# A hybrid decoder block on eight cores: the state-space stage's order around its ring of waits, split real and imaginary tables, and a gated unit with two places

## The chip, the cores and the metric

The kernel runs on the 8 cores of one Trainium2 chip. The metric is the device time of one execution in microseconds (us), that of the slowest core; the number quoted is the median of the runs. Each core computes 1024 of the 2048 positions of one of four sequences, with no exchange between cores. A core has five engines that run their own queues of instructions and meet only at semaphores: TensorE (PE, matmuls; PEld its weight loads), VectorE (DVE), ScalarE (ACT), GpSimd (POOL) and SyncE (SP, which here only issues transfers). POOL and SP issue DMA transfers, which 16 DMA engines carry out.

## The reference, cut to what matters

One layer: adaptive norm, a projection, two mixers side by side (a diagonal state-space mixer and dilated attention), an output projection, a SwiGLU channel mixer and a last norm.

```python
mod = (silu(c) @ w_mod + b_mod)              # six rows of 2048: sh1, sc1, gt1, sh2, sc2, gt2
h = rmsnorm(x, g_mix) * (1 + sc1) + sh1
u, q, k, v = split(h @ w_in)
# state space: 64 groups of 16 channels, 64 complex states each
abar, bbar = discretize(a, b, dt)
state[t] = abar * state[t-1] + bbar @ u[t]
y = real(c @ state) + d * u
vg = gelu(y)
y_ssm = vg * sigmoid(vg @ w_glu + b_glu)     # the gated unit
x = x + gt1 * (concat(rmsnorm(y_ssm), rmsnorm(y_att)) @ w_out)
x = x + gt2 * ((silu(h2 @ w_gate) * (h2 @ w_up)) @ w_down)
```

## The kernel before

Six stages run one after the other, and at the end of each all engines meet (`stage_end`): norm and projection setup (`h_`), attention (`a_`), state space (`m_`), gated unit (`g_`), output projection with the second norm (`o_`), feed-forward (`f_`).

**The state-space stage** goes over 8 channel tiles `ct` of 128 channels (8 groups of 16). Time is cut into 16-step blocks, so that the recurrence becomes matmuls with tables. For a tile:
- POOL (`products`, L854) multiplies powers of the transition with B (parts 0 and 1) and with C (parts 2 and 3): four products a part, into one of two sets of buffers `mul`. It may write a set when VectorE has summed the part before last in it (`m_add`).
- VectorE (`sums`) turns each part's four products into real and imaginary tables: `GAb` from parts 0 and 1 (L1033, L1034), `CAst` from parts 2 and 3 (L1042, L1043). `CAst` holds the real part in partitions 0 to 63 and the imaginary one in 64 to 127, for each of 8 groups, so a sum is written as four instructions on 64 partitions. There is one `CAst`: its next sums wait for `y_all` of the tile before (`m_y`).
- TensorE transposes `GAb` (`g_turn`, L1144; ScalarE copies the result to `G`), multiplies `CAst` with B (`lags`, L1155; ScalarE and VectorE copy the result to `Kb`, four banks of two groups in turn over two PSUM banks), and SP writes `Kb` eight times, shifted, into `T01` (`t_in`, L808).
- The input `u` of the tile: TensorE projects it (`u_proj`, L1124, four chunks of 16 matmuls, PSUM banks 0 and 1), ScalarE copies it to `uT`, SP stores `uT` to memory (`ud`, L793) and, when that has landed, reads it back in another order into `Ush` (L798, eight transfers). `v_in` (L1167) multiplies `Ush` with `G`.
- VectorE (`scan`, L1069 to L1096) rotates and scans the result and writes the states `Xst`; `y_all` (L1179 to L1183) adds `T01` x `Ush` and `CAst` x `Xst`; ScalarE applies the gelu, and SP stores `vgsh` (L816).
- **A lodger:** the last four modulation rows (`w_mod`, 4 MB in memory for each of eight pieces, 2 MB in `wbig`) are computed on the side: `mod_load` by POOL (L167), `mod_products` by TensorE into bank 0 (L173), `mod_row` by VectorE (L181), `mod_store` and `mod_bias` by SP. `mod_load` of a piece waits until the products of the piece before are done (`g_mm`), since there is one `wbig`.

The order is written out by hand. TensorE: `u_proj(0)`, `g_turn(0)`, `lags(0)`, then for each tile `v_in(ct)`, `u_proj(ct+1)`, `mod_products(8+ct)`, `y_all(ct)`, `g_turn(ct+1)`, `lags(ct+1)`. POOL: `products(ct)`, the load of `wu` for `ct+2`, `mod_load(9+ct)`. VectorE: `scan(ct)`, `tables(ct+1)`, `sums(ct+1)`, `lag0(ct+1)`, `mod_row(8+ct)`.

**The gated unit** multiplies `vgT` (the stored `vgsh`, read back by SP, L1211) with `wgl` (`w_glu`, loaded by POOL at the start of the stage, L1214). For each of 8 row tiles `jt` and two halves `hc`: 8 matmuls (L1266) into PSUM bank `hc`, a sigmoid by ScalarE into the one tile `gte` (L1235), the gating by VectorE into the one tile `osm` (L1253); then for the whole `jt` ScalarE squares `osm` into `ysel` (L1239) and scales it into `yT` (L1240), and POOL adds the squares up (L1226). POOL also issues here the loads of the four quarters of `w_out` (L1219), the first of them into `wbig`.

**The output stage** takes `w_out`'s quarter `dc` for product `n = 4 tt + dc` (L1467); its first products are scaled by VectorE (L1404), which waits for the rows that SP loads at the start of the stage (L1313, L1314). POOL issues the first feed-forward weights (L1304).

## Time and profile before

| what | value |
|---|---|
| median of 3 runs | 2577.18 us (2565.38 to 2734.74) |
| the profiled execution | 2563.12 us; span of its slowest core 2561.5 us |
| spans of the eight cores | 2537.2 to 2561.5 us, mean granted clock 0.847 to 0.852 |
| busy, share of the span | PE 72%, DVE 34%, ACT 24%, POOL 21% |
| chain that ended last | PE 52%, DVE 14%, DMA 9%, issue 8%, ACT 7%, POOL 6% |
| state-space stage | about 921 to 1373 us |
| gated unit | about 1373 to 1451 us |
| output stage | about 1451 to 1614 us |
| feed-forward | 1614 us to the end, TensorE busy for nearly all of it |

Times in the rows count from the first instruction of the span. A row of the timeline has start, length, engine, line, what is written from what, the shape and the count, and in brackets the idle time before it with what ended it. Busy time of one engine that lies beside another's wait is no cost; the chain of waits tells which work stood in line.

### The profile page before, as it was taken

To read this page: it belongs to the slowest core of one execution; us is meant where nothing else is said; L and a number is where in the kernel's file an instruction comes from. 1 tells how busy PE (TensorE), PEld (TensorE's weight loads), DVE (VectorE), ACT (ScalarE), POOL (GpSimd) and SP (SyncE) were. 2 spreads that over 40 slices of the span, in tenths; PEclk is the share of its full clock that TensorE was granted. 3 is DMA by queue.
4 is the path that set the end of the run, shared out by engine and by line. 5 is a ranking of instruction groups with operands and counts; after the bars stand their busy time and mean duration, and the time that the engine had idled before them with its cause. 6 is when DMAs were issued, how large, how long until landed. Compare 5 with 4: busy or idle time off the path is not lost.

```text
span 2561.5 us, 27921 instructions; the slowest of 8 cores (2537.2 to 2561.5 us)
## 1 busy us (share of the span) xinstructions
PE 1835.1 (72%) x10000; PEld 876.1 (34%) x10000; DVE 866.8 (34%) x1307; ACT 602.2 (24%) x1003; POOL 531.3 (21%) x487
## 2 busy tenths in 40 slices
PE   2221158778878743545543688899999999999998
PEld 0111123444434421222221243344444444344433
DVE  0034455656046636566562266110011001000013
ACT  0023322555235522222221333100000000000012
POOL 0000001222022213453451343100001000104430
PEclk8655579888989876767766899899999999999989
DMA  9932153312067472465556992946546544375535
GB/s 157 163 90 99 66 82 56 41 18 26 9 103 112 71 97 35 84 106 83 86 97 112 188 204 83 140 66 89 76 66 85 80 66 107 87 111 92 82 58 132
DMA packets 291799, 230.67 MB, mean 90 GB/s; under 512 B 90544, under 2 KB 273328, under 8 KB 287184
## 3 DMA queue, kind: packets, MB, share of 16 engines
q0 software_dynamic: 226544, 146.81, 41.7%
q1 hardware_dynamic: 65120, 82.08, 12.1%
q8 instruction: 82, 1.34, 0.2%
q14 instruction: 53, 0.43, 0.1%
HBM read 345.61 MB, written 23.10 MB: 144 GB/s over the span
## 4 chain that ended last, share of the span: by engine, by line
PE 52%; DVE 14%; DMA 9%; issue 8%; ACT 7%; POOL 6%; SPq 2%; DVEq 0%; POOLq 0%; ACTq 0%
PE ps L1628 24%; PE ps L1632 11%; DMA wm<-w_mod 5%; PE ps L1124 4%; POOL mul L854 4%; PE ps L629 3%; PE ps L1467 2%; DVE ps L587 2%; POOL spare L421 2%; DVE ps L588 2%; PE ps L639 2%; PE ps L173 1%; DVE yT L271 1%; DVE hb L275 1%; DVE CAst L1042 1%
## 5 line engine op out<-in xcount | busy, mean ns | idle before, releaser
L1628 PE MATMUL ps<-yT,hT 128*128 128x512 bf16 x2816 | 610.5, 380 | 1.5 <-ACTq L141 1.5
L1628 PEld LDWEIGHTS ps<-yT,hT 128*128 128x128 bf16 x2816 | 276.1, 98 | 335.7 <-issue 5.2
L1632 PE MATMUL ps<-yT,actT 128*128 128x512 bf16 x1248 | 279.6, 386 | 11.5 <-DMA yT<-w_down 11.5
L1581 DVE TENSOR_TENSOR actT<-ps,sg 128x512 bf16<-128x512 f32 x88 | 60.9, 692 | 554.1 <-PE ps L1628 554.1
L639 PE MATMUL ps<-hT,wkq 128*128 128x512 bf16 x768 | 184.5, 397 | 11.5 <-DVE spare L562 7.1
L1559 ACT ACTIVATE sg<-ps 128x512 f32<-128x512 f32 x88 | 52.5, 597 | 547.7 <-PE ps L1628 547.7
L1632 PEld LDWEIGHTS ps<-yT,actT 128*128 128x128 bf16 x1248 | 123.1, 99 | 165.8 <-issue 23.1
L1124 PE MATMUL ps<-hT,wu 128*128 128x512 bf16 x512 | 119.7, 397 | 40.8 <-ACT uT L885 29.2
L421 POOL TENSOR_TENSOR spare<-spare,sinT 128x512 f32<-128x512 f32 x48 | 60.8, 1267 | 377.9 <-ACT spare L460 377.9
L629 PE MATMUL ps<-wbig,hT 128*128 128x512 bf16 x512 | 114.7, 387 | 30.0 <-DMA wbig<-w_in 26.2
L295 PE MATMUL ps<-consts,hb 128*128 128x128 bf16 x256 | 29.8, 308 | 146.7 <-DVE hb L275 146.7
L1304 POOL DMA_DIRECT2D hT<-w_gate x22 | 25.3, 1149 | 469.8 <-PE ps L1628 456.9
L479 ACT ACTIVATE Pt<-ps,spare 128x1024 bf16<-128x1024 f32 x64 | 71.3, 1114 | 170.5 <-DVE ps L588 165.8
L639 PEld LDWEIGHTS ps<-hT,wkq 128*128 128x128 bf16 x768 | 74.4, 101 | 104.3 <-issue 27.2
L587 DVE TENSOR_TENSOR ps<-ps,yT 128x1024 f32<-128x1024 f32 x64 | 78.2, 1222 | 55.6 <-PE ps L660 55.1
L1589 DVE TENSOR_TENSOR sg<-ps,gt 128x512 f32<-128x512 f32 x24 | 16.5, 691 | 222.1 <-PE ps L1632 217.4
L669 PE MATMUL ps<-consts,Pt 128*128 128x128 bf16 x512 | 43.9, 235 | 66.2 <-ACT Pt L486 66.2
L1467 PE MATMUL ps<-wo,yT 128*128 128x512 bf16 x384 | 85.9, 384 | 3.7 <-DVE spare L1404 3.7
L1567 ACT ACTIVATE consts<-hT 128x512 bf16<-128x512 f32 x32 | 20.2, 630 | 288.5 <-POOL hT L1547 228.6
L1124 PEld LDWEIGHTS ps<-hT,wu 128*128 128x128 bf16 x512 | 51.2, 101 | 106.7 <-issue 53.0
L1144 PE MATMUL ps<-consts,GAb 128*128 128x128 bf16 x128 | 16.2, 306 | 98.7 <-DVE GAb L1034 98.7
L854 POOL TENSOR_TENSOR mul<-yT,Bn 128x512 f32<-128x512 f32 x64 | 73.4, 1178 | 56.0 <-DVE Cn L1014 55.9
(281 smaller groups left out, 2476.3 us busy)
## 6 DMA issues: line engine op xcount, KB each, us to landing
wbig<-w_mod POOLq DMA_DIRECT2D x20, 2048.0 KB, 19.0
hT<-w_gate POOLq DMA_DIRECT2D x22, 1024.0 KB, 9.4
hT<-w_up POOLq DMA_DIRECT2D x22, 1024.0 KB, 13.5
yT<-w_down POOLq DMA_DIRECT2D x39, 512.0 KB, 11.0
xt<-xb SPq DMA_DIRECT2D x16, 1024.0 KB, 4.8
wm<-w_mod POOLq DMA_DIRECT2D x4, 2048.0 KB, 27.2
wkq<-w_in POOLq DMA_DIRECT2D x16, 512.0 KB, 7.7
hT<-xb SPq DMA_DIRECT2D x32, 256.0 KB, 7.5
```

What stands on the lines that cost most here:

```text
L421: pool.tensor_tensor(out=like(t2, i), in0=like(qs, i), in1=kq_view(sinT[:], i), op=ALU.mult).then_inc(a_t2, 1)
L479: act.activation(out=P[s % 2], in_=pair[s % 2], func=AF.Exp, scale=-1.0, bias=nmx[:, s:s + 1], accum_out=lsum[:, s:s + 1]).then_inc(a_exp, 1)
L587: go(dve.tensor_tensor(out=sc, in0=sc, in1=maskt[:, r:5 + 2 * r + n:4 + r + n, :], op=ALU.add))
L629: mm = pe.matmul(ps[n % 2], lhsT=hT[:, kt, 128 * b:128 * b + 128], rhs=wv[:, kt, :], start=(kt == 0), stop=(kt == KT - 1))
L639: mm = pe.matmul(like(ps[n % 2], i), lhsT=wkq[it % 3][:, kt, :], rhs=kq_view(hT[:, kt, :], i), start=(kt == 0), stop=(kt == KT - 1))
L854: pool.tensor_tensor(out=outs[k].rearrange("p (i k c) -> p i k c", i=2, c=16), in0=a[u], in1=x[v], op=ALU.mult).then_inc(m_mul, 1)
L1124: mm = pe.matmul(ps[tc % 2], lhsT=wu[ct % 2][:, kt, :], rhs=hT[:, kt, tc * 512:(tc + 1) * 512], start=(kt == 0), stop=(kt == KT - 1))
L1467: mm = pe.matmul(ps[2 * (n % 3) + half], lhsT=yT[:, ct, tt * 128:(tt + 1) * 128], rhs=wo[dc][:, ct, :], start=(ct % 8 == 0), stop=(ct % 8 ...
L1559: act.activation(out=sg[n % 2][:], in_=ps[n % 4], func=AF.Silu).then_inc(f_silu, 1)
L1581: dve.tensor_tensor(out=actT[:, f, hc * 512:(hc + 1) * 512], in0=ps[4 + n % 4], in1=sg[n % 2][:], op=ALU.mult).then_inc(f_act, 1)
L1628: mm = pe.matmul(ps[bank], lhsT=wt[:, kt, f2 * 128:(f2 + 1) * 128], rhs=h2T[:, kt, tsl], start=(kt == 0), stop=(kt == KT - 1))
L1632: return pe.matmul(ps[tt], lhsT=actT[:, 4 * fb + fi, tt * 128:(tt + 1) * 128], rhs=wdslot(11 * dc + fb)[:, fi, :], start=(fb == 0 and fi = ...
```

## The change

In the state-space stage TensorE's order becomes `u_proj(0)`, `mod(0)`, `g_turn(0)`, `lags(0)`, and for each tile `v_in(ct)`, three chunks of `u_proj(ct+1)`, `y_all(ct)`, the fourth chunk, `mod(ct+1)`, `g_turn(ct+1)`, `lags(ct+1)`. So modulation piece `8+ct` is multiplied in the pass of its own tile, ahead of POOL's load that waits for it. VectorE adds the row ahead of `lag0`, and SP stores it behind `t_in`. ScalarE's gelu stands between the third and the fourth copy of a tile's input.

`CAst` becomes `CA[0]` and `CA[1]`, real and imaginary, each with all 128 partitions (two groups of a pair side by side); in the same way `Bst` becomes `Bb` and `Xst` becomes `Xb`. A sum or a state is then two instructions on 128 partitions. A product that ran over 128 rows (real over imaginary) is two on 64 rows that add up in PSUM. The groups of a pair lie in two PSUM banks (`ps[6 + g % 2]`), and the lag products take groups of one parity a bank.

`wgl` moves from `hT` into `wbig` and is loaded by POOL at the end of the state-space stage, after the last modulation products. `gte` and `osm` get a second place each, the gated products four PSUM banks for two, and ScalarE's square and scale of a row tile move behind the sigmoids of the next. Of `w_out` three quarters are loaded in the gated unit, the fourth, which now takes `wbig`, at the start of the output stage.

```diff
@@ the state-space stage: tiles
-            Bst = sb("Bst", [128, 64, 16], BF16, ph)
+            Bb = [sb("Bb%d" % i, [128, 32, 16], BF16, ph) for i in range(2)]
-            CAst = sb("CAst", [128, 8, 272], BF16, ph)
+            CA = [sb("CA%d" % i, [128, 4, 272], BF16, ph) for i in range(2)]
@@ m_sp
+            mod_store(sp, 8)
+            mod_bias(sp, 10)
             for ct in range(8):
...
                 if ct < 7:
                     t_in(ct + 1)
-                mod_store(sp, 8 + ct)
-                if ct < 6:
-                    mod_bias(sp, 10 + ct)
+                    mod_store(sp, 9 + ct)
+                if ct < 5:
+                    mod_bias(sp, 11 + ct)
@@ m_gps, at its end
+            pool.wait_ge(g_mm, 16)
+            pool.dma_start(out=wgl, in_=w_glu.rearrange("(kt p) n -> p kt n", p=128)).then_inc(s_wgl, 16)
@@ m_act
-            for ri in range(2):
-                for g2 in range(2):
-                    act.activation(out=Bst[64 * ri:64 * ri + 64, g2::2, :], in_=Bn[ri][64 * g2:64 * g2 + 64, :, :], func=AF.Copy).then_inc(m_bst, 1)
+            for ri in range(2):
+                act.activation(out=Bb[ri][:], in_=Bn[ri][:], func=AF.Copy).then_inc(m_bst, 1)
@@ m_vec, sums
-                    for g2 in range(2):
-                        rows = slice(64 * g2, 64 * g2 + 64)
...
-                        c.then(dve.tensor_tensor(out=CAst[0:64, gsl_, :], in0=v[0], in1=v[1], op=ALU.subtract))
-                        ins = dve.scalar_tensor_tensor(out=CAst[64:128, gsl_, :], in0=v[2], scalar=-1.0, in1=v[3], op0=ALU.mult, op1=ALU.subtract)
...
+                    c.then(dve.tensor_tensor(out=CA[0][:, isl, :], in0=v[0], in1=v[1], op=ALU.subtract))
+                    dve.scalar_tensor_tensor(out=CA[1][:, isl, :], in0=v[2], scalar=-1.0, in1=v[3], op0=ALU.mult, op1=ALU.subtract).then_inc(m_add, 1)
@@ m_vec, scan
-                for g2 in range(2):
...
+                c.then(dve.tensor_tensor(out=X[0], in0=q[0], in1=q[1], op=ALU.subtract))
+                dve.tensor_tensor(out=X[1], in0=q[2], in1=q[3], op=ALU.add).then_inc(m_X, 1)
@@ m_pe, y_all
-                    pe.matmul(o[:, 0:64], lhsT=E[:, 16:144], rhs=X, start=False, stop=True)
+                    for ri in range(2):
+                        pe.matmul(o[:, 0:64], lhsT=E[ri][:, 16:144], rhs=X[ri], start=False, stop=(ri == 1))
@@ m_pe, the order
-            u_proj(0)
+            def mod(ct):
+
+                pe.wait_ge(m_uT, 2 * (4 * ct + 3))
+                mod_products(pe, 8 + ct, 0)
+            u_proj(0, range(4))
+            mod(0)
             g_turn(0)
             lags(0)
             for ct in range(8):
                 v_in(ct)
                 if ct < 7:
-                    u_proj(ct + 1)
-                    pe.wait_ge(m_uT, 2 * (4 * (ct + 1) + 3))
-                else:
-                    pe.wait_ge(g_ev, 15)
-                mod_products(pe, 8 + ct, 0)
+                    u_proj(ct + 1, range(3))
                 y_all(ct)
                 if ct < 7:
+                    u_proj(ct + 1, range(3, 4))
+                    mod(ct + 1)
                     g_turn(ct + 1)
                     lags(ct + 1)
@@ the gated unit
-        ysel, osm = (hview[:, 16384 + 2048 * i:18432 + 2048 * i].bitcast(F32) for i in range(2))
-        gte = hview[:, 20480:21504].bitcast(F32)
+        ysel = hview[:, 16384:18432].bitcast(F32)
+        osm = [hview[:, 18432 + 2048 * i:20480 + 2048 * i].bitcast(F32) for i in range(2)]
+        gte = [hview[:, 22528 + 1024 * i:23552 + 1024 * i].bitcast(F32) for i in range(2)]
@@ g_gps
-            g_wgl(pool)
-            for dc in range(4):
-                pool.dma_start(out=wo[dc][:], in_=wov[:, :, dc * 512:(dc + 1) * 512]).then_inc(o_wo, 16)
+            for dc in range(3):
+                pool.dma_start(out=wo[dc][:], in_=wov[:, :, dc * 512:(dc + 1) * 512]).then_inc(late_w[dc], 16)
@@ g_pe
-                    if n >= 2:
-                        pe.wait_ge(s_gte, n - 1)
+                    if n >= 4:
+                        pe.wait_ge(s_gte, n - 3)
@@ o_gps
+            pool.dma_start(out=wo[3][:], in_=wov[:, :, 1536:2048]).then_inc(late_w[3], 16)
             for w in range(2):
                 f_load(pool, w)
```

TensorE in one pass of the state-space stage. In before (`L1179` to `L1183` are the first group of `y_all`, with seven more like it):

```order
L1167 MATMUL ps<-Ush,Gst 64x128 x32
L1124 MATMUL ps<-hT,wu 128x512 x64
L173 MATMUL ps<-wbig,csb 1x512 x16
L1179 MATMUL ps<-Ush,T 128x64
L1180 MATMUL ps<-spare,CAst 128x64
L1181 MATMUL ps<-Ush,T 128x64
L1182 MATMUL ps<-Ush,T 128x64
L1183 MATMUL ps<-spare,CAst 128x64
```

After the change the same place, up to the first group of `y_all`:

```order
L1173 MATMUL ps<-Ush,Gst 64x128 x32
L1126 MATMUL ps<-hT,wu 128x512 x48
L1186 MATMUL ps<-Ush,T 128x64
L1188 MATMUL ps<-spare,CA 128x64 x2
L1189 MATMUL ps<-Ush,T 128x64
L1190 MATMUL ps<-Ush,T 128x64
L1192 MATMUL ps<-spare,CA 128x64 x2
```

and behind its last group:

```order
L1126 MATMUL ps<-hT,wu 128x512 x16
L173 MATMUL ps<-wbig,csb 1x512 x16
L1146 MATMUL ps<-consts,GAb 128x128 x16
L1160 MATMUL ps<-CA,Bb 16x256 x16
L1173 MATMUL ps<-Ush,Gst 64x128 x32
```

`y_all` has moved ahead of the last quarter of the projection (16 of the 64 matmuls of L1124, now L1126) and of the modulation products, which now stand directly before the turns; the lag products are 16 for 8.

VectorE between the tables of the next tile and its `lag0`. In before:

```order
L1033 TENSOR_TENSOR GAb<-mul_0,mul_1 128x512 [waits m_mul,m_tr]
L1034 TENSOR_TENSOR GAb<-mul_2,mul_3 128x512
L1042 TENSOR_TENSOR CAst<-mul_0,mul_1 64x2x272 [waits m_mul,m_y]
L1043 SCALAR_TENSOR_TENSOR CAst<-mul_2,mul_3 64x2x272
L1042 TENSOR_TENSOR CAst<-mul_0,mul_1 64x2x272
L1043 SCALAR_TENSOR_TENSOR CAst<-mul_2,mul_3 64x2x272
```

After the change:

```order
L1047 TENSOR_TENSOR GAb<-mul_2,mul_3 128x512
L1053 TENSOR_TENSOR CA<-mul_0,mul_1 128x544 [waits m_mul,m_y]
L1054 SCALAR_TENSOR_TENSOR CA<-mul_2,mul_3 128x544
L1053 TENSOR_TENSOR CA<-mul_0,mul_1 128x544 [waits m_mul,m_y]
L1054 SCALAR_TENSOR_TENSOR CA<-mul_2,mul_3 128x544
L181 TENSOR_TENSOR mrow<-ps,mrow 1x512 [waits g_mm,g_bm1]
L1062 TENSOR_TENSOR Dd<-consts,d 16x128 [waits m_tp,m_K]
```

A part's sum has two instructions where it had four, and the modulation row (L181) stands ahead of `lag0` (L1062).

POOL at the end of the state-space stage and in the two stages behind it. In before:

```order
L1214 DMA hT<-w_glu 128x8x1024 [waits arrived]
L1219 DMA wbig<-w_out 128x16x512
L1219 DMA wo<-w_out 128x16x512 x3
L1223 COPY spare<-hT 128x1024 [waits s_sq]
L1226 TENSOR_TENSOR spare<-spare,hT 128x1024 [waits s_sq,s_sqsum] x7
L1304 DMA hT<-w_gate 128x16x256 [waits arrived]
```

After the change:

```order
L873 DMA wbig<-w_glu 128x8x1024 [waits g_mm]
L1228 DMA wo<-w_out 128x16x512 [waits arrived]
L1228 DMA wo<-w_out 128x16x512 x2
L1232 COPY spare<-hT 128x1024 [waits s_sq]
L1235 TENSOR_TENSOR spare<-spare,hT 128x1024 [waits s_sq,s_sqsum] x7
L1348 DMA wbig<-w_out 128x16x512 [waits arrived]
L1317 DMA hT<-w_gate 128x16x256
```

`w_glu` has moved ahead of the stage's end, and one of the four loads of `w_out` behind the end of the gated unit, ahead of the first feed-forward weights.

## Rows read from the trace of the kernel before

**Rows 1.** Busy time by stretch (start:end, length, PE, PEld, DVE, ACT, POOL, clock, DMA share)

```profile
1206.00:1254.00 48.00, 24.86 (x176) 12.57 (x176) 28.67 (x40) 12.45 (x21) 22.27 (x18) 0.71 0.57 92
```

**Rows 2.** The chain that ended last, state-space stage (start, length, what)

```profile
1011.81 0.60 PE ps L1155 x2
...
1257.08 14.08 PE ps L1124 x64
1271.16 3.56 PE ps L173 x16
...
1348.49 0.60 PE ps L1155 x2
```

**Rows 3.** Timeline of POOL in one pass

```profile
1275.26 1.14 POOL L167 DMA_DIRECT2D wbig<-w_mod  x1 [25.52 <-PE ps L173]
...
1290.63 1.10 POOL L854 TENSOR_TENSOR mul<-AKr,Cn 128x544 f32<-128x544 f32 x1
1291.70 1.58 POOL L854 TENSOR_TENSOR mul<-AKi,Cn 128x544 f32<-128x544 f32 x1
```

**Rows 4.** Timeline of DVE in two passes

```profile
1251.44 0.72 DVE L1043 SCALAR_TENSOR_TENSOR CAst<-mul,mul 64x544 bf16<-64x544 f32 x1
...
1257.35 0.69 DVE L1069 TENSOR_TENSOR yT<-ps,rotc 128x512 f32<-128x512 f32 x1 [0.51 <-PE ps L1167]
...
1266.47 0.42 DVE L1096 TENSOR_TENSOR spare<-yT 64x256 bf16<-64x256 f32 x1
...
1269.66 0.69 DVE L951 SCALAR_TENSOR_TENSOR rotc<-rots,spare 128x512 f32<-128x512 f32 x1
...
1281.99 1.53 DVE L1034 TENSOR_TENSOR GAb<-mul,mul 128x512 bf16<-128x512 f32 x1
...
1333.53 0.68 DVE L1033 TENSOR_TENSOR GAb<-mul,mul 128x512 bf16<-128x512 f32 x1
```

**Rows 5.** Timelines of ACT and of PE behind y_all

```profile
1276.12 1.28 ACT L922 ACT_TABLE_LOAD   x1 [4.11 <-PE ps L1183]
...
1283.67 1.01 PE L1144 MATMUL ps<-consts,GAb 128*128 128x128 bf16 x8 [7.69 <-DVE GAb L1034]
```

**Rows 6.** Landing of w_mod (L167), SP's issues, and landing of Ush (L798)

```profile
DMA to landing us min/median/max: 18.8/19.2/25.8
...
1272.08 0.34 SPq L793 DMA_DIRECT2D ud<-uT  x1
1275.00 6.37 SPq L798 DMA_DIRECT2D Ush<-ud  x8
...
DMA to landing us min/median/max: 2.3/7.6/9.9
```

**Rows 7.** The gated unit: PE, SP and landing of vgT (L1211), ACT, POOL

```profile
1396.22 9.39 PE L1266 MATMUL ps<-hT 128*128 128x512 bf16 x32 [30.71 <-DMA hT<-w_glu]
...
1412.87 1.89 PE L1266 MATMUL ps<-hT 128*128 128x512 bf16 x8 [1.93 <-ACT hT L1235]
...
1373.40 4.00 SPq L1211 DMA_DIRECT2D hT<-vgd  x8
DMA to landing us min/median/max: 3.8/9.3/17.0
...
1410.06 1.06 ACT L1239 ACTIVATE hT<-hT 128x1024 f32<-128x1024 f32 x1 [1.15 <-DVE hT L1253]
...
1416.21 1.06 ACT L1239 ACTIVATE hT<-hT 128x1024 f32<-128x1024 f32 x1 [1.15 <-DVE hT L1253]
...
1423.62 2.35 POOL L1226 TENSOR_TENSOR spare<-spare,hT 128x1024 f32<-128x1024 f32 x1 [3.81 <-ACT hT L1239]
```

**Rows 8.** The output stage: PE, then POOL's queue (packets, MB, share) 1450 to 1470, 1470 to 1500

```profile
1472.70 3.42 PE L1467 MATMUL ps<-wo,yT 128*128 128x512 bf16 x8 [3.72 <-DVE spare L1404]
...
q0 software_dynamic: 519, 0.27, 12.1%
...
q0 software_dynamic: 4380, 2.23, 60.5%
```

More of the change, by code:

```diff
@@ L765, in build @@
         mgt = spare[:, 1024:1536]
-        Xst = [spare[:, 1536 + 256 * i:1792 + 256 * i].bitcast(BF16).rearrange("p (g n) -> p g n", n=64) for i in range(2)]
+        Xb = [[spare[:, 1536 + 256 * i + 128 * k:1664 + 256 * i + 128 * k].bitcast(BF16).rearrange("p (i n) -> p i n", n=64) for k in range(2)]
+              for i in range(2)]
         akr0, aki0, akt0 = (mul[0][i][:, 0:528] for i in range(3))
@@ L876, in m_act, with u_out @@
                 act.activation(out=t, in_=t, func=AF.Exp).then_inc(m_sin, 1)
-            def u_out(ct):
+            def u_out(ct, tcs):
                 if ct > 0:
                     act.wait_ge(m_uw, 16 * ct)
-                for tc in range(4):
+                for tc in tcs:
                     act.wait_ge(m_proj, 4 * ct + tc + 1)
@@ L921, in y_out @@
                     act.wait_ge(m_vw, 128 * ct)
[L922 to L923 removed]
+                act.activation(out=vgsh[:].rearrange("p (i g2) x -> p g2 i x", g2=2), in_=psall[:, 3072:4096].rearrange("p (g2 i x) -> p g2 i x", g2=2, x=128),
+                               func=AF.Gelu).then_inc(m_gelu, 1)
+            u_out(0, range(4))
             turned(0)
@@ L928, in m_act @@
                 if ct < 7:
-                    u_out(ct + 1)
+                    u_out(ct + 1, range(3))
                 y_out(ct)
+                if ct < 7:
+                    u_out(ct + 1, range(3, 4))
                 if ct < 7:
@@ L1110, in m_vec, with u_proj @@
                         sums(ct + 1, part)
+                    mod_row(dve, 9 + ct, 0)
                     lag0(ct + 1)
-                mod_row(dve, 8 + ct, 0)
         def m_pe(pe):
-            def u_proj(ct):
+            def u_proj(ct, tcs):
                 pe.wait_ge(m_wu[ct % 2], 16 * (ct // 2 + 1))
-                for tc in range(4):
+                for tc in tcs:
                     if 4 * ct + tc >= 2:
@@ L1228, in g_act, with kept @@
         def g_act(act):
+            def kept(jt):
+                act.wait_ge(s_osm, 4 * jt + 4)
+                if jt > 0:
+                    act.wait_ge(s_sqsum, jt)
+                act.activation(out=ysel, in_=osm[jt % 2], func=AF.Square).then_inc(s_sq, 1)
+                act.activation(out=yT[:, jt, :], in_=osm[jt % 2], func=AF.Identity, scale=gsl[:, jt:jt + 1]).then_inc(s_yT, 1)
             for jt in range(8):
@@ L1275, in build @@
         with ExitStack() as ph:
-            wo = [wbig] + [sb("wo%d" % i, [128, KT, 512], BF16, ph) for i in range(1, 4)]
+            wo = [sb("wo%d" % i, [128, KT, 512], BF16, ph) for i in range(3)] + [wbig]
             gt1, sh2, G2 = (sb(n, [128, D], F32, ph) for n in ("gt1", "sh2", "G2"))
@@ L1306, in build @@
             "one", "ssq", "ms", "root", "rsq", "S", "A", "tA", "tB", "gt", "add"))
-        o_wo, o_mod, n_spill, n_g2 = sem("o_wo"), sem("o_mod"), sem("n_spill"), sem("n_g2")
+        o_mod, n_spill, n_g2 = sem("o_mod"), sem("n_spill"), sem("n_g2")
+        WD = 9
+        late_w = [sem("late_w%d" % i) for i in range(WD)]
         o_x = [sem("o_x%d" % i) for i in range(3)]
@@ L1495, in build @@
         gfin = [spare[:, i * 512:(i + 1) * 512] for i in range(2)]
-        f_wd = [sem("f_wd%d" % i) for i in range(WD)]
         f_x1 = [sem("f_x1%d" % i) for i in range(4)]
```

82 lines of the change are left out of this document (36 added, 46 removed).

## The prediction

> **What bounds the kernel now.** I began with the busy time by stretch [rows 1]: in the 48 us of one pass of the state-space stage no engine is busy for more than 29 of them, so the stretch is bound by waits, and the chain of waits says which [rows 2]. The second products of a pass (L1155) start at 1011.81 for the first channel tile and at 1348.49 for the last, seven passes later: (1348.49 - 1011.81) / 7 = **48.1 us a pass**. Inside a pass the chain runs over TensorE's projection (14.08) and modulation products (3.56), then over POOL's table products, then over VectorE's sums, back to L1155. POOL's own row shows why [rows 3]: it sat idle 25.52 us for the modulation products, because the weight load L167 stands in its queue ahead of the next tile's products. TensorE's work and POOL's work of one pass stand one behind the other, though neither needs the other's result.
>
> **The state-space pass, step by step.** After the change the modulation products of a tile stand ahead of its own turns, before POOL reaches the load that waits for them. POOL then waits only for VectorE's sums. I take t = 0 at the end of the last sum of a tile (1252.16 in before) and walk to the same point of the next tile.
>
> VectorE first [rows 4]. Before, its scan starts at 1257.35 (t = 5.2), the last of the four 0.45 us steps that write X ends at 1266.89 (14.7), the tables end at 1270.35 (18.2). After: two X instructions in place of four, -0.9. The lag products are 16 matmuls in place of 8, on half the rows; no row shows that form, so bounds: nothing, since the step is paced by the copies of its banks, up to a doubling of four times 0.3, half of the 0.60 that two pairs take [rows 2]; I take +0.5. POOL now runs beside the scan: its first eight products (8 x 1.1) start after its two DMA issues, about t = 0.8, and reach to t = 9 or 10, where VectorE's two-input SBUF steps begin at t = 8. One clash, +1.0: the contended sum takes 1.53, the same one alone 0.68 [rows 4]. The tables end at 18.2 - 0.9 + 0.5 + 1.0 = 18.8. The first pair of sums, alone, takes 1.3: 20.1. Only now may POOL write the third block: four products, two of them beside a pair of sums, 2 x 1.58 + 2 x 1.07 = 5.3 by [rows 3]: 25.4. The fourth block is the same: 30.8. The last pair of sums is two whole instructions where there were four on 64 partitions; a 64-partition one alone is 0.72 and I take the same for 128, since the time goes by elements in a row: 2 x 0.75 and 0.1 of waking, **32.4**. That ring of VectorE and POOL is what comes next.
>
> Does another ring end later? TensorE: v_in ends at t = 5.4, three quarters of the projection 10.6 more: 16.0; X is there at 15.3. y_all has 56 matmuls for 40; 40 took about 1.2 us, from 1274.7 (the end of the modulation products in [rows 2]) to 0.2 us before ScalarE's table load at 1276.12 [rows 5], so 1.7: 17.7. Last quarter 3.5, modulation 3.6, two turns of 1.01 [rows 5]: 26.8. It waits 5.6 us for VectorE: covered. The modulation weights: issued by POOL at about t = -0.4 behind a fourth of their bytes; landing alone 18.8 to 25.8, median 19.2 [rows 6]; with some 4 for the load ahead they are there at 23.4. Needed at 21.2, so TensorE gets to 29.0, still ahead of 32.4. The input's way through memory: uT complete at 22.1, the store and its receipt 2.9 (1272.08 to 1275.00), the issue of the eight reads 6.37 beside the weights, landing 2.3 at best and 7.6 in the median [rows 6]: between 22.1 + 2.9 + 6.4 + 2.3 = 33.7 and 22.1 + 2.9 + 6.4 + 7.6 = 39.0. v_in wants it at 32.4 + 3.5 = 35.9. The weights of the next tile are only issued at 31, so most of these reads run quiet, but the margin is thin. The table T: eight transfers from t = 4.1; by the same rows 6.4 of issue and 2.3 or 7.6 to land: 12.8 or 18.1 against 16.0, which pushes the input's way by up to 2. So a pass lies between 32.4 and about 38. I take **33.5**, one microsecond for such a brush, since the quiet figure leaves 2.2 us. Seven passes: 7 x (48.1 - 33.5) = **102 us** gained.
>
> The rule on the shared port in the Trainium skill ("SBUF — State Buffer", "SBUF: two separate sides") is that a VectorE instruction with two SBUF inputs and a GpSimd one that reads SBUF exclude each other for the whole instruction. By it all 16 products and all such VectorE steps of a pass stand in one line, which this case's 1.53 beside 0.68 bears out. It would leave a floor under the pass, below which no better order gets; the rows-only sum of that floor is in the first rival.
>
> **Head and tail of the stage.** Estimates, all small. The casts of B are two ScalarE instructions for four on the way to the first tables: -1.3. The first tile's sums are four instructions fewer, at 0.72 to 1.53 each, half of it hidden: -2.7. The last modulation row is stored a pass earlier, so the stage no longer ends with that store: -1.5. Together **5.5**, bounds 0 and 7.
>
> **The gated unit.** TensorE waited 30.71 us, by its row for w_glu [rows 7]. Loading it ahead seems to give all of that. But the eight vgT loads were issued from 1373.40 to 1377.4 and the slowest landing is 17.0 [rows 7], so the last came at about 1394: 2 us before the first product at 1396.22. In the new order the first w_out load takes w_glu's place beside them, so I take **2** (12 if they land in the median 9.3). The loop takes 1416.21 - 1410.06 = 6.15 us from one Square to the next. With two places and four banks what remains is the larger of TensorE, 2 x 1.89 = 3.8, and the one place of the squares: Square 1.06, POOL's addition 2.35, two wakings of 0.2, 3.8 too, plus clashes of 0 to 0.7 with VectorE's multiply. I take 4.2: 7 x (6.15 - 4.2) = **14**.
>
> **What is given back.** One w_out quarter can no longer be loaded during the unit, since w_glu lies in its place. It is issued when the next stage starts, and TensorE wants it for its fourth product, which ran at 1472.70 [rows 8], 21 us into the stage. In those 20 us SP's transfers had the engines: POOL's queue moved 0.27 MB from 1450 to 1470 and 2.23 MB in the 30 us after [rows 8]. The quarter is 2 MB. Its packets are twice as long as w_gate's, so it would move 0.5 MB by 1470, and the other 1.5 at between 0.074 MB/us (2.23 / 30) and twice that: 10 to 20 us, 1480 to 1490. While TensorE stands still SP has no new tile to move, so the last third runs fast: 1487 or 1488, a stall of **15**; bounds 3 (SP's queue yields half the engines) and 25. The FFN weights go behind it, by the length of this load later; their first product is not due for another 100 us.
>
> **Sum.** Profiled execution 2563.1 (span 2561.5): - 102 - 5.5 - 2 - 14 + 15 = 2454.6, so **2455**. The median before, 2577.2, is 14 above its own profiled run and 12 above the fastest; a median after may stand a few us over my number for the same reason.
>
> **Rivals.**
> 1. *Better than that.* A pass has 16 products at 1.1 and about 12.5 us of VectorE steps with two SBUF inputs: 30 us if they follow without a gap; 31 is conceivable if the clashes fall well, and the w_out quarter may land in time. 2563 - 120 - 5.5 - 16 + 5 = 2427. Against it: the walk leaves POOL idle for 9 us while it waits for the scan.
> 2. *The transfers take over.* The DMA engines are busy for 0.57 of a 48 us pass [rows 1]; the same bytes in 33.5 us are 0.82. If reads of the input land at 7.6 each time, the pass is 38 to 39: 2563 - 67 - 5.5 - 16 + 15 = 2490, up to 2500. For it: Ush landed at 7.6 in before when beside the weights. Against: they are issued before these weights.
> 3. *Slower.* TensorE's modulation products now stand ahead of the turns and lag products of the same tile, so weights that come late hold up everything. To lose 2% the pass must grow to 48.1 + (51 + 6.5) / 7 = 56 us, which needs these weights 51 us after their issue; the longest in [rows 6] is 25.8. The 6.5 is what the other terms give.
> 4. *It does next to nothing.* The sums of the second half wait for y_all, whose reads of CA they overwrite. If y_all came so late that POOL waited on through them, passes would stay near 45 and the total near 2563 - 22 - 5.5 - 16 + 15 = 2535. The walk has y_all end at 17.7 and these sums due at 25.4.
>
> **What would show it.** In the profile after: L1160 (the lag products) every 33.5 us; POOL's wait for L173 gone, its longest wait now for GAb; VectorE waiting for POOL before the CA sums; TensorE's wait before L1160 about 5 us; no wait for Ush or T (that would be rival 2); TensorE's first gated product about 2 us sooner after the stage starts; its pairs every 4.2 us; a new wait of 15 us for w_out. I am wrong if the pass is set by something outside VectorE and POOL, or if the quarter lands in time.

## The result, and the profile after

| | median of its runs (us) | ratio to before, 95% interval |
|---|---|---|
| before, run beside it | 2574.0 | |
| after the change | 2533.6 | 0.985 [0.981, 0.989] |

The change gains 1.5%, some 40 us, where the sum of the prediction gave 108; 2533.6 lies outside the range of 2415 to 2505. The profiled run of after has a span of 2530.4 us. Some executions of any kernel are disturbed and take several per cent longer: the ratios leave them out, and where they are half or more of an experiment's runs (e3, e6, e9, e11, e13) its time below is that of the others.

To see where the gain went I cut the span of each core at the same matmuls and took the median over the eight cores (us). "Head" is from the first product of the input projection to the first v_in (the products that turn Ush with Gst, L1173 in after); "pass" is one seventh of the time from the first v_in to the last matmul of the last one, so each pass reads 0.3 us long; "tail" ends at the first gated product, "unit" at the first output product, "out" at the first product of the feed-forward (FFN), and "ffn" ends where its last matmul starts.

| kernel | head | pass | tail | unit | out | ffn |
|---|---|---|---|---|---|---|
| before | 80.3 | 48.3 | 43.2 | 58.5 | 157.6 | 930.3 |
| after | 82.8 | 42.0 | 40.9 | 42.9 | 175.2 | 932.5 |

Seven passes gained 44 us, the unit 16, the tail 2; the head gave back 3, the output stage 18 and the FFN 2. That adds up to some 40. The closeness to the 40 of the medians is partly luck: in these two profiles the time ahead of the head, which no edit touches, is 930.2 us in before and 934.9 in after (932 to 938 in the experiments), so the median span of the cores fell by 37.

The chain of waits of after in one pass (start, length, what) answers [rows 2]:

```profile
1198.86 11.94 PE ps L1126 x47
...
1215.85 5.08 PE ps L1126 x15
1221.39 0.39 ACT uT L895
1221.84 2.62 DMA ud<-uT
1224.58 0.32 SPq L804
...
1229.18 8.81 DMA Ush<-ud
1237.99 0.35 issue
1238.34 1.93 PE ps L1173 x32
```

POOL's table products and VectorE's sums, on the chain before, are no longer on it. In their place stands the input's way through memory: the projection's last quarter (L1126 x15; the profile misses one of its 16 matmuls), its copy uT, the store, the issue of the reads, their landing, v_in. TensorE's waits from 900 to 1600 us (total, times, longest) say the same:

```profile
PE ps L1173 <- DMA Ush<-ud: 67.4, 7, 13.8
PE ps L1279 <- DMA hT<-vgd: 26.6, 1, 26.6
...
PE ps L1484 <- DMA wbig<-w_out: 23.4, 1, 23.4
```

Two things are new in that ring. First y_all, timeline of TensorE: the first of its eight groups in before, and in after.

```profile
1274.64 0.20 PE L1179 MATMUL ps<-Ush,T 128*128 128x64 bf16 x1
1274.68 0.19 PE L1180 MATMUL ps<-spare,CAst 128*128 128x64 bf16 x1
...
1274.80 0.19 PE L1179 MATMUL ps<-Ush,T 128*128 128x64 bf16 x1
```

```profile
1210.64 0.19 PE L1186 MATMUL ps<-Ush,T 128*128 128x64 bf16 x1
1210.76 0.23 PE L1188 MATMUL ps<-spare,CA 64*128 64x64 bf16 x2
1210.92 0.20 PE L1189 MATMUL ps<-Ush,T 128*128 128x64 bf16 x1
1210.96 0.19 PE L1190 MATMUL ps<-Ush,T 128*128 128x64 bf16 x1
1211.09 0.23 PE L1192 MATMUL ps<-spare,CA 64*128 64x64 bf16 x2
1211.25 0.20 PE L1186 MATMUL ps<-Ush,T 128*128 128x64 bf16 x1
```

A group took 0.16 us (1274.64 to 1274.80) and takes 0.61. The step from one matmul to the next of its shape is 0.04 (1210.92 to 1210.96); a step across a change between 128 and 64 rows is 0.12 to 0.14 (1210.64 to 1210.76, 1211.25 to the next group's 1211.39), so a change costs about 0.09, and a group has four of them. y_all takes 5.2 us (1210.64 to 1215.85) for the predicted 1.7. The Trainium skill ("TensorEngine Tiling (Array Packing)", "Tiling Modes") says that a change of tiling mode drains TensorE; these rows fit that.

Second, the clock behind it. Busy time by stretch (PE, PEld, DVE, ACT, POOL, granted clock, DMA share); the first row answers [rows 1], the others are y_all and the quarter behind it:

```profile
1198.60:1240.30 41.70, 30.73 (x198) 15.41 (x200) 21.32 (x33) 12.34 (x20) 20.75 (x18) 0.79 0.65 109
```

```profile
1210.80:1215.80 5.00, 4.88 (x57) 3.42 (x57) 3.41 (x4) 0.75 (x2) 3.37 (x3) 1.00 0.01 3
1215.80:1221.00 5.20, 5.15 (x16) 1.88 (x16) 3.03 (x2) 2.31 (x2) 5.20 (x5) 0.67 0.00 0
```

In y_all, a stretch of small matmuls, the granted clock was 1.00, the upper level of 2.4 GHz. In the quarter behind it the mean was 0.67, so most of it ran at the lower level of 1.2 GHz, and it took 5.07 us instead of 3.5. DMA stood at nothing for these ten microseconds, and then everything was issued at once. POOL's timeline, and the landing of the Ush reads (L804), which answers the 2.3/7.6/9.9 of [rows 6]:

```profile
1212.43 1.43 POOL L862 TENSOR_TENSOR mul<-AKr,Cn 128x544 f32<-128x544 f32 x1 [19.11 <-DVE GAb L1047]
...
1222.69 1.21 POOL L835 DMA_DIRECT2D wu<-w_in  x1
1225.02 1.14 POOL L167 DMA_DIRECT2D wbig<-w_mod  x1 [1.11 <-PE ps L173]
1226.17 8.13 POOL L862 TENSOR_TENSOR mul<-yT,Bn 128x512 f32<-128x512 f32 x8
```

```profile
DMA to landing us min/median/max: 2.2/6.9/11.2
```

POOL's 25.52 us for the modulation products [rows 3] are down to 1.11, as forecast, and its long wait (19.11) is for GAb. But it issues both weight loads (1222.69 and 1225.02) before and while SP issues the reads (1224.58 to 1229.18), and the last read lands 8.81 later.

The gated unit answers [rows 7], ScalarE's Squares, then SP's issue of the vgT reads and TensorE's first product:

```profile
1386.12 1.06 ACT L1242 ACTIVATE hT<-hT 128x1024 f32<-128x1024 f32 x1 [0.40 <-POOL spare L1235]
...
1389.83 1.06 ACT L1242 ACTIVATE hT<-hT 128x1024 f32<-128x1024 f32 x1 [0.46 <-POOL spare L1235]
```

```profile
1346.94 4.63 SPq L1224 DMA_DIRECT2D hT<-vgd  x8
1365.96 29.28 PE L1279 MATMUL ps<-hT,wbig 128*128 128x512 bf16 x125 [26.65 <-DMA hT<-vgd]
```

The period fell from 6.15 to 3.71, and w_glu's wait became one for vgT: from the first issue to the first product it was 22.8 us (1373.40 to 1396.22) and is 19.0. In the output stage, against [rows 8], the quarter loaded late:

```profile
1445.04 5.02 PE L1484 MATMUL ps<-wbig,yT 128*128 128x512 bf16 x15 [23.38 <-DMA wbig<-w_out]
```

### The profile page after: what moved, and what is told of

Its sections match the earlier page's. It is cut to its first block, busy times and chain, and to the rows that moved or that the text cites. A ratio compares the mean times of both kernels' runs of the same rounds, so it can differ in the third digit from the quotient of the medians.

```text
span 2530.4 us, 28107 instructions; the slowest of 8 cores (2499.9 to 2530.4 us)
## 1 busy us (share of the span) xinstructions
PE 1865.2 (74%) x10036; PEld 898.2 (35%) x10192; DVE 812.4 (32%) x1259; ACT 600.3 (24%) x1001; POOL 523.1 (21%) x487
## 3 DMA queue, kind: packets, MB, share of 16 engines
q0 software_dynamic: 226544, 146.81, 42.5%
## 4 chain that ended last, share of the span: by engine, by line
PE 53%; DMA 14%; DVE 12%; issue 8%; ACT 6%; POOL 4%; SPq 3%; DVEq 0%; ACTq 0%; POOLq 0%
PE ps L1643 24%; PE ps L1647 11%; DMA wm<-w_mod 5%; PE ps L1126 5%; PE ps L629 3%; DMA Ush<-ud 3%; PE ps L1484 2%; DVE ps L587 2%; PE ps L639 2%; POOL spare L421 2%; DVE ps L588 2%; DMA wbig<-w_out 2%; DVE yT L271 1%; DVE hb L275 1%; SPq L804 1%
## 5 line engine op out<-in xcount | busy, mean ns | idle before, releaser
L1647 PE MATMUL ps<-yT,actT 128*128 128x512 bf16 x1223 | 276.3, 384 | 12.5 <-DMA yT<-w_down 11.2
L1126 PE MATMUL ps<-hT,wu 128*128 128x512 bf16 x496 | 133.3, 435 | 43.1 <-ACT uT L895 22.2
L1126 PEld LDWEIGHTS ps<-hT,wu 128*128 128x128 bf16 x512 | 55.1, 110 | 116.9 <-issue 74.7
L669 PE MATMUL ps<-consts,Pt 128*128 128x128 bf16 x512 | 43.2, 233 | 64.6 <-ACT Pt L486 64.6
L629 PEld LDWEIGHTS ps<-wbig,hT 128*128 128x128 bf16 x512 | 51.0, 100 | 93.7 <-issue 37.1
L588 DVE TENSOR_SCALAR_CACHE_REDUCE ps<-ps 128x1024 f32<-128x1024 f32 x64 | 78.9, 1233 | 7.7
```

Source lines behind the costliest of these rows:

```text
L588: dve.tensor_scalar(out=pair[s % 2], in0=pair[s % 2], scalar1=-scale, scalar2=3e38, op0=ALU.mult, op1=ALU.min, accum_out=nmx[:, s:s + 1]). ...
L629: mm = pe.matmul(ps[n % 2], lhsT=hT[:, kt, 128 * b:128 * b + 128], rhs=wv[:, kt, :], start=(kt == 0), stop=(kt == KT - 1))
L1126: mm = pe.matmul(ps[tc % 2], lhsT=wu[ct % 2][:, kt, :], rhs=hT[:, kt, tc * 512:(tc + 1) * 512], start=(kt == 0), stop=(kt == KT - 1))
L1647: return pe.matmul(ps[tt], lhsT=actT[:, 4 * fb + fi, tt * 128:(tt + 1) * 128], rhs=wdslot(11 * dc + fb)[:, fi, :], start=(fb == 0 and fi = ...
```

## The experiments

Stage lengths, medians over the cores as above, and ratio to before:

| kernel | head | pass | tail | unit | out | ratio |
|---|---|---|---|---|---|---|
| e2 old order, tables split | 75.8 | 47.2 | 46.8 | 58.5 | 156.2 | 0.997 [0.996, 0.998] |
| e1 new order, table stacked | 83.5 | 36.4 | 37.6 | 42.9 | 175.5 | 0.970 [0.969, 0.972] |
| e4 gated unit alone | 78.9 | 48.2 | 36.3 | 43.3 | 176.9 | 1.001 [0.999, 1.002] |
| e6 whole projection first | 82.4 | 32.7 | 42.9 | 42.8 | 176.7 | none |
| e9 y_all grouped by rows | 82.4 | 37.4 | 39.4 | 43.4 | 177.3 | 0.972 [0.966, 0.978] |
| e3 weight loads held | 80.9 | 40.2 | 41.0 | 42.7 | 175.2 | none |
| e7 w_out quarter early | 82.0 | 42.5 | 42.9 | 43.4 | 158.0 | 0.980 [0.975, 0.986] |
| e8 = e6 + e7 | 81.2 | 32.5 | 47.0 | 43.2 | 155.4 | 0.956 [0.954, 0.958] |
| e10 = e8 + e9 | 81.2 | 37.4 | 43.1 | 42.9 | 156.6 | 0.965 [0.961, 0.969] |
| e11 = e10, VectorE freed | 74.8 | 32.2 | 43.4 | 43.0 | 157.5 | 0.950 [0.947, 0.953] |
| e12 = e11, late loads | 76.2 | 32.1 | 51.9 | 43.3 | 156.6 | 0.952 [0.950, 0.955] |
| e13 = e12, table stacked | 79.6 | 35.6 | 51.8 | 43.5 | 157.9 | 0.967 [0.965, 0.970] |

### Taking the change apart: e1, e2, e4

**e2_old_order_split** takes only the split tiles; **e1_new_order_stacked** takes everything but them, with this y_all:

```diff
-                    for ri in range(2):
-                        pe.matmul(o[:, 0:64], lhsT=E[ri][:, 16:144], rhs=X[ri], start=False, stop=(ri == 1))
+                    pe.matmul(o[:, 0:64], lhsT=E[:, 16:144], rhs=X, start=False, stop=True)
```

(the sums into CAst and the writes of X are again instructions on 64 partitions, and the lag products are 8 matmuls.) **e4_unit_only** is before with the new unit and output stage.

> The changed kernel with its new order of the state-space stage, but the tables, the casts of B and the states stacked in one tile again (real over imaginary), as before the change. In the changed kernel a pass is 41 to 42 us from one v_in to the next, and TensorE waits 8 to 14 us in it for the input's reads (Ush). Theory A: the ring v_in, projection, y_all, last quarter, uT, store, reads, v_in sets the pass. y_all took 5.0 us there and 1.4 before, and the quarter behind it 5.1 where 3.5 is full clock; stacked again the pass falls by 4 to 5 us, to about 37, and the execution by 30 us or so, to 2500, although VectorE has four more instructions in the sums and two more in the states. Theory B: VectorE's and POOL's ring sets the pass; then these instructions make it longer by 2 to 4 us and the execution by 15 to 25.

> The kernel before with nothing changed but the split of the tables, the casts and the states into a real and an imaginary tile; the old order of all engines and the old gated unit. The old ring goes over y_all, POOL's products and the sums. Theory A (the split costs TensorE about what it saves VectorE): y_all 5 us for 1.4 and the lag products some 0.5 more, the sums in line about 3 to 4 us less: a pass of 48 to 50 us, the execution within 1% of before. Theory B (the split is a gain of its own, TensorE's doubling hidden): passes of 44 to 45, 20 to 28 us less.

> The kernel before with only the changed gated unit: two places, four banks, w_glu loaded ahead into wbig, and the fourth quarter of w_out loaded in the output stage. In the changed kernel the stretch from the first gated product to the first output product fell from 64 to 42.6 us, and that from the first output product to the first feed-forward product rose from 153.7 to 177. Theory A: the two are exchange, and this kernel comes out within 5 us of before (0.2%). Theory B: the stall for w_out in the changed kernel came from something in the new order, and this kernel gains 15 to 25 us.

Measured: 2490.0, 2561.0 and 2568.7 us; the first theory of each came out, e2's pass of 47.2 a little under its 48 to 50. (The forecasts of e4 and e7 say 64 and 153.7 for before, which starts the output stage at its second product; from the first, as in the tables, it is 58.5 and 157.6.) The order alone is worth 12 us a pass; the split alone 1. Together they give only 6: within the new order **the split costs 5.6 us a pass**, and without it the kernel is some 40 us faster. In e1 TensorE's wait for Ush is one of 6.8 us, and VectorE's sums set the pass:

```profile
PE ps L1168 <- DVE CAst L1055: 87.3, 8, 12.8
```

e4 shows that unit and output stage together are worth nothing: -15.2, +19.3, and about -7 in the tail, of which the whole run shows nothing (0.999 to 1.002).

### The ring through memory: e6, e9, e3

**e6_projection_whole** puts all four quarters ahead of y_all (and the copies on ScalarE the same way):

```diff
-                    u_proj(ct + 1, range(3))
+                    u_proj(ct + 1, range(4))
                 y_all(ct)
                 if ct < 7:
-                    u_proj(ct + 1, range(3, 4))
                     mod(ct + 1)
```

> The changed kernel with y_all behind the whole projection of the next tile instead of behind three quarters of it (ScalarE's gelu behind all four copies accordingly). Theory A: y_all's 5.0 us and the slow quarter behind it (1.6 us) leave the ring over the input's reads; a pass falls from 41.5 to about 35 us, the execution by 7 x 6.5 = 45 us, to about 2488; TensorE's wait for Ush shrinks little, since both sides of it move. Theory B: VectorE's and POOL's ring sets the pass; y_all later delays the sums that wait for it, and nothing is gained (0 to +10 us).

Measured 2467.5 and 2471.9. TensorE in one pass:

```profile
1175.40 13.76 PE L1124 MATMUL ps<-hT,wu 128*128 128x512 bf16 x62 [0.16 <-issue]
1189.00 0.19 PE L1184 MATMUL ps<-Ush,T 128*128 128x64 bf16 x1
...
1194.55 5.82 PE L173 MATMUL ps<-wbig,csb 128*1 128x512 bf16 x16
```

y_all is as slow as in after (1189.00 to 1194.55) and the clock is low again, 0.79 in it and 0.62 behind it (5.82 for the 3.6 of L173), but nothing that the input needs stands there. The pass is 32.7, where about 35 was expected. That this is near the 32.4 which the prediction walked for VectorE and POOL is luck, for TensorE's own work sets it. Between 1040 and 1265 us TensorE's longest wait is 2.4 us, and VectorE's sums wait for TensorE's y_all (from 900 to 1600 us: total, times, longest):

```profile
DVE CA L1051 <- PE ps L1190: 30.2, 7, 5.2
```

e8 below (32.5) shows the same: TensorE waits for nothing longer than 1.2 us there, VectorE 24.1 for y_all.

**e9_y_grouped** leaves the quarter where it is and orders y_all by rows: first all products with T (128 rows), then those with CA (64), so that of 32 changes only one stands inside y_all:

```diff
                 for g in range(8):
...
+                    pe.matmul(o[:, 0:64], lhsT=T[:, 0:128], rhs=u[:, 0, :], start=(g < 2), stop=False)
+                    pe.matmul(o[:, 64:128], lhsT=T[:, 128:256], rhs=u[:, 0, :], start=False, stop=False)
+                    pe.matmul(o[:, 64:128], lhsT=T[:, 0:128], rhs=u[:, 1, :], start=False, stop=False)
+                for g in (0, 2, 4, 6, 1, 3, 5, 7):
...
+                    for ri in range(2):
+                        pe.matmul(o[:, 0:64], lhsT=E[ri][:, 16:144], rhs=X[ri], start=False, stop=False)
```

> The changed kernel with the 56 matmuls of y_all in another order: first the 24 on 128 rows for all groups, then the 16 on the lower 64 rows, then the 16 on the upper. In the changed kernel a group takes 0.62 us for 7 matmuls, and the profile shows a gap of 0.12 us at each step between a 128-row and a 64-row matmul, where the weight load starts late. Theory A (the change of shape costs, not the half rows): 2 changes in place of 32 take y_all from 5.0 to about 2 us, the pass from 41.5 to 38.5, and if the quarter behind it runs at full clock again, to 37; 20 to 30 us off the execution. Theory B (a 64-row matmul is slow itself): y_all stays above 4 us.

```profile
1191.20 3.63 PE L1126 MATMUL ps<-hT,wu 128*128 128x512 bf16 x16
1194.76 3.61 PE L173 MATMUL ps<-wbig,csb 128*1 128x512 bf16 x16
```

Measured 2492.4 and 2502.8. y_all takes some 1.7 us and the quarter behind it 3.63 at a granted clock of 1.00: the order of shapes made both losses. The pass is 37.4, not 42.0, and TensorE waits for VectorE instead of Ush. So this is the ring of VectorE and POOL as the change has it, and it takes 37.4 and not 32.4. What is longer are the last sum, walked as 0.75, and the product Dd in lag0, 0.27 alone:

```profile
1203.52 4.30 DVE L1054 SCALAR_TENSOR_TENSOR CA<-mul,mul 128x544 bf16<-128x544 f32 x1
1208.35 4.58 DVE L1062 TENSOR_TENSOR Dd<-consts,d 16x128 f32<-16x128 f32 x1
```

The reason is in e10 below.

**e3_loads_held** holds POOL's two weight loads until the reads have landed:

```diff
+                if ct < 7:
+                    pool.wait_ge(m_ur, 128 * (ct + 1))
                 if ct < 6:
```

> The changed kernel, but POOL issues the next tile's weights (wu and the piece of w_mod) only when the reads of the input (Ush) have landed, where it issued them 1 to 3 us after those reads' store. In the changed kernel the last read lands 8.8 us after its issue; runs in which the reads stand apart from the weights show 2.2 to 3.5. Theory A (the reads are slow because the weights were issued beside them): the wait for Ush falls by 5 to 6 us a pass; the weights come some 8 us later than before, needed 20 us after v_in begins, so 1 to 4 us of it may come back as a wait for w_mod: a pass of 36 to 38 us for 41.5, the execution 25 to 35 us shorter. Theory B (reads this small take 8 us whatever runs beside them): the pass stays at 41 or grows by the later weights.

The median landing falls to 3.0 us, and the pass only to 40.2, where 36 to 38 was expected (2518.0 us, one run). TensorE's waits, and POOL:

```profile
PE ps L1188 <- DVE spare L1103: 26.0, 6, 9.1
PE ps L1175 <- DMA Ush<-ud: 25.5, 6, 10.1
```

```profile
1220.46 1.21 POOL L835 DMA_DIRECT2D wu<-w_in  x1 [6.62 <-DMA Ush<-ud]
1221.67 1.15 POOL L167 DMA_DIRECT2D wbig<-w_mod  x1
1222.83 8.59 POOL L862 TENSOR_TENSOR mul<-yT,Bn 128x512 f32<-128x512 f32 x8
```

```profile
1224.79 5.72 DVE L1083 TENSOR_TENSOR yT<-yT 128x512 f32<-128x512 f32 x1
```

POOL's eight products now fall on VectorE's scan (from 1222.39), where the step L1083, 0.68 in after, takes 5.72; X comes late and y_all with it. So the contention is real, but holding POOL's queue is no cure: what stands behind a held load is held too.

### The late quarter of w_out: e7, e8

**e7_w_out_early** puts w_glu in hT's free half and loads the quarter into w_glu's old place a stage earlier; **e8_whole_w_out** is that and e6.

```diff
+            pool.dma_start(out=wo[3][:], in_=wov[:, :, 1536:2048]).then_inc(late_w[3], 16)
```

> The changed kernel, but w_glu goes where it lay before (in hT, free once the last projection is done) and the fourth quarter of w_out is loaded into wbig right behind it, at the end of the state-space stage. Theory A (the 23 us that the output stage lost are its wait for this quarter, whose load stood against SP's transfers): the output stage returns to 151 to 154 us from 175, the unit stays at 43, the execution is 21 to 24 us shorter, near 2510. Theory B (the loads ahead only move the crowding): the tail of the state-space stage or the unit's first product comes later by as much, and less than 8 us remain.

> The two edits that each gained, together and without the grouped output product: the whole projection ahead of y_all (pass 32.7 there) and the last quarter of w_out issued a stage early (output stage 158 instead of 175). Theory (VectorE, blocked behind a row of POOL's products, is what lengthened the pass of the version with the grouped product, since the faster y_all let POOL start them before VectorE's last sum): here y_all is slow again, w_mod's buffer comes free later, POOL starts the products after the last sum, and the pass is about 33 us. Total 2467.5 - 17, and about 10 back for the wait on T in the last pass: 2450 to 2462. Rival (the early 2 MB load, not the grouping, made that pass 37): pass 36 to 38, total about 2480.

2521.1 us, with the output stage at 158.0: 17 of its 18 us came back, 2 were lost in the tail and 3 in the passes, so 12 us of the 21 to 24 forecast were gained (its interval just overlaps that of after). e8 gives 2453.3, 80 us under after, where the two edits alone gave 64 and 12; its tail is 4 us longer than e6's (47.0), with a wait of up to 14.8 us for T.

### VectorE behind POOL: e10, e11, e12, e13

**e10_whole_w_out_grouped** adds e9's y_all to e8.

> Three pieces together: y_all behind the whole projection, w_glu in hT with the fourth quarter of w_out ahead of the stage's end, and y_all's matmuls grouped by their rows. If they add, the state-space pass is 32 us (the ring of VectorE and POOL), the output stage 152 us: 2466 (the run with the whole projection) less 22 for w_out, less 0 to 5 for the grouping, about 2442. If the loads at the end of the stage get in the way of the last pass: 2450 to 2460.

2480.1 where 2442 was expected, 27 us **slower** than e8, though TensorE's work is shorter. VectorE and POOL in one pass:

```profile
1206.54 4.32 DVE L1054 SCALAR_TENSOR_TENSOR CA<-mul,mul 128x544 bf16<-128x544 f32 x1
...
1211.38 4.57 DVE L1062 TENSOR_TENSOR Dd<-consts,d 16x128 f32<-16x128 f32 x1
```

```profile
1206.01 1.16 POOL L167 DMA_DIRECT2D wbig<-w_mod  x1
1207.16 8.64 POOL L862 TENSOR_TENSOR mul<-yT,Bn 128x512 f32<-128x512 f32 x8
```

With y_all short, w_mod's buffer is free sooner, POOL issues the load at once and starts the next tile's products 0.6 us into VectorE's last sum, which alone takes 0.72. The sum's record ends at 1210.86, inside the fourth product:

```profile
1210.20 1.56 POOL L862 TENSOR_TENSOR mul<-yT,Bn 128x512 f32<-128x512 f32 x1
```

The three products before it took 1.07 to 1.09 each, this one 1.56. So by these records the sum waited for three in a row and then went ahead of the fourth. Dd, which starts at 1211.38, ends at 1215.95, just behind the last of the other four. The Trainium skill ("SBUF — State Buffer", "SBUF: two separate sides") says that whichever of two such instructions starts first holds the ports that they share for its whole length, and that the other blocks. Waiting for whole instructions fits these rows; that the first to start goes first does not: the sum's record starts before POOL's first product, and it waited all the same. Why the sum ahead of it took 1.59 (1205.02, beside POOL's two issues alone) stays open, as in e11 the same pair of issues left both sums at 0.72.

**e11_freed** takes both away; diag is the product Dd, taken out of lag0:

```diff
-                    pool.wait_ge(m_add, blk - 1)
+                    pool.wait_ge(m_add, blk - 1 if part else blk)
```

```diff
                     for part in range(4):
+                        if part == 2:
+                            diag(ct + 1)
                         sums(ct + 1, part)
```

> The version with the whole projection, the grouped output product and the early w_out (2480.1, pass 37.4), with two edits on VectorE's account alone: POOL's first four products of a tile wait for the last sum of the tile before instead of the last but one, and the small product Dd is made ahead of the sums of part 2 instead of behind the last one. Theory (VectorE's last sum took 4.32 us and Dd 4.57 us only because POOL ran products beside them): the last sum goes to 0.7 to 1.6 us, Dd to about 0.3, the lags come some 7 us sooner, and the pass falls to 31 to 33 us: 2480 - 7 x 5 = 2445 (2438 to 2455). Rival (TensorE's order or a transfer, T or Ush, holds the pass and VectorE's wait only lies beside it): pass stays at 36 to 37, total 2475 to 2482.

```profile
1208.64 1.10 POOL L862 TENSOR_TENSOR mul<-AKi,Cn 128x544 f32<-128x544 f32 x1
1209.69 1.20 POOL L167 DMA_DIRECT2D wbig<-w_mod  x1
1211.44 4.08 POOL L862 TENSOR_TENSOR mul<-yT,Bn 128x512 f32<-128x512 f32 x4 [0.54 <-DVE CA L1054]
```

```profile
1201.28 1.19 DVE L1059 TENSOR_TENSOR Dd<-consts,d 16x128 f32<-16x128 f32 x1
...
1210.56 0.72 DVE L1054 SCALAR_TENSOR_TENSOR CA<-mul,mul 128x544 bf16<-128x544 f32 x1
```

A wait of 0.54 us given to POOL, with Dd out of its way, takes 5.2 us off each pass; the two edits were not run apart. Now the chain of waits does run over POOL's products and VectorE, and the pass of 32.2 is the ring that the prediction walked. Measured 2435.3 and 2441.4, ratio 0.950: the shortest time of the study, though e12's interval overlaps its own.

**e12_freed_late_loads** issues the loads of w_glu and w_out only after T has landed; **e13_stacked_freed** is e12 with e1's stacked table and y_all, in e1's order of quarters.

> As the freed version, and the 2 MB loads of w_glu and of w_out's last quarter are issued only once T of the last tile has landed, instead of right behind POOL's last products. Theory (the two loads slow T's writes on SyncE's queue: TensorE waited for T 14.6 us once, against about 5 in the held version): that wait falls to 5 to 8 us, the stage from the last input product to the first gated one goes from 43 to about 37, and the total is 5 to 8 us under that of the freed version. Rival (the writes are slow by themselves, or vgd's reads take the blow instead): same total within 2 us, or the hT<-vgd wait grows by what T's shrinks by.

> The new order with one stacked table tile (2490.0, pass 36.4), the last quarter of w_out early, both loads after T, and VectorE freed in the same two ways. Theory: the output stage gains 17 as it did before, TensorE's wait for VectorE's eight sums of 64 rows remains, since those eight cost VectorE about 11 us where four of 128 rows cost 6, so the pass goes to 34 to 36: total 2465 (2458 to 2474), slower than the freed version with two tiles. Rival (the split tiles give VectorE nothing that counts once the waits are arranged): as fast as the freed version or faster.

e12: 2445.7, 5 to 8 us less than e11 expected and none measured. Its rival came true. T's wait of 14.3 us is gone, and TensorE waits longer for vgT by the same 14.3 (27.3 in e11):

```profile
PE ps L1287 <- DMA hT<-vgd: 41.6, 1, 41.6
```

The tail grew by 8.5 on the median core; why by so much I did not trace. e13: ratio 0.967, pass 35.6 as expected, total 2480.2 and 2484.9 against 2465 expected; e12's longer tail was missing from that sum and accounts for about half of it. With VectorE freed and y_all grouped, the split is worth 3.5 us a pass (32.1 for 35.6). It was the alternation of shapes that made it a loss. (e13 also keeps e1's order of quarters; its pass is set by VectorE's sums, 64.0 us of waits for CAst, so I count that for little.)

## Why the prediction was wrong, point by point

- **The order and POOL's wait: right.** 25.52 us for the modulation products became 1.1.
- **VectorE and POOL's ring, 32.4: not the bound in after, and too short as the change has it.** In after VectorE's last sum ends at 1224.28 (1223.56 + 0.72), 27.7 us after v_in began at 1196.60, and the lag products were done at 1229.5; v_in had to wait until 1238.34. Where the input comes in time and TensorE is quick (e9, e10), this ring takes 37.4: the walk allowed POOL's products one clash of 1.0, and they cost the last sum 3.6 and Dd 4.3. Only with both taken away (e11) is it 32.2. In after this was hidden: TensorE, late by y_all and the quarter, kept POOL's load (1225.02) until the last sum was over (1224.28).
- **The failed step: the input's way through memory.** The walk had it from one v_in to the reads' landing as 12.5 to y_all + 1.7 + 3.5 + 0.9 + 2.9 + 6.4 + 2.3 to 7.6 = 30.2 to 35.5, past the ring's 32.4 only where the reads are slow, and 1.1 were added for that. Measured, between the rows above: 14.04 + 5.21 + 5.01 + 0.98 + 2.74 + 4.60 + 8.81 + 0.35 = 41.74, one pass. Of the 6.2 over the high end 3.5 are "56 matmuls for 40, so 1.7", which scaled a count and did not ask what a different shape costs; 1.5 are the lower clock behind y_all; 1.5 the projection, which began at the lower level too (granted clock 0.50 from 1196.6 to 1199 and 0.68 to 1204). Landing added 1.2 and the issue gave 1.8 back.
- **"Most of these reads run quiet": wrong.** It set POOL's loads at 31 and the reads at 25 to 31. The three delays of TensorE moved the reads onto the loads, 8.81 for 2.3: a margin called thin was spent by the term ahead of it. Holding the loads (e3) netted 1.8 us a pass, what it cost POOL's products included, while e9, without the delays, gained 4.6 and e6, with the quarter ahead of them, 9.3. So of the 8.5 by which the pass was too long, 4.6 lie in the delays of y_all and what followed, and an estimated 3.9 (37.4 for 33.5) in the ring's clashes.
- **Rival 2 is the nearest:** its wait (Ush) is the one that came, its pass (38 to 39) 3 short, since it let the transfers be slow but not TensorE. Its 2500 is the slowest case that the range, up to 2505, took in, and y_all's delays were in neither.
- **Head and tail, 5.5, and the unit's start, 2: 7.5 forecast, none measured.** The tail, which has the unit's start in it, gained 2.3, the head lost 2.5. By its own rows the start gained 3.8 (22.8 to 19.0). Of the head 4.0 were forecast for casts and sums, and the split alone (e2) gave 4.5 (80.3 to 75.8); the new order alone (e1) lost 3.2, for which the sum had no term. Why is open; e11's head is 8 shorter than after's.
- **The unit's loop, 14: nearly right.** 7 x (6.15 - 3.71) = 17, and the clash allowance of 0.4 did not come. The whole stage gained 16.
- **The late quarter, 15: undersized.** TensorE waited 23.4 for it, and the output stage is 18 longer. The mechanism was right, and e7 shows that it could be had back.
- The misses add up: passes 102 - 44 = 58, head and tail 7.7, quarter 3, FFN 2, less 2 on the unit, is 69; the gain forecast was 108, the gain measured 40.

## What to carry to other kernels

When an edit changes the shape of matmuls, price the changes of shape in their new order as well as the count: put all matmuls of one row count together, or keep the shape. When two rings are within a few microseconds, put ahead whatever feeds the longer round trip (here the last quarter of the projection), since each delay on TensorE also moves its transfers onto others. And if one engine gets faster, look at what its sooner release lets POOL start, and against which VectorE step: a wait of half a microsecond for POOL can be worth five.
